# Statistics, splits and the first tiles of a two-block network taken in another order

## The diff under test

At a layer norm the sums of the second half are taken earlier, the mean and the variance are separate steps (mean behind the second tile of the first half, variance behind the third), and the square root's work for the second half stands among the first half's tiles. For RMS norms the second half's sum stands behind the fourth tile. At the start, the first weight unit is loaded and split in two parts, after the first input tile, and the second unit behind the fourth tile; TensorE begins with the first unit alone. The delta heads' gate is multiplied in ahead of the norm, and VectorE makes the high half. The first recurrent gates' sigmoids stand ahead of the last tile's high half. The last two query units are made together, tile by tile, so that their inputs are overwritten as they are read. Some weight splits stand elsewhere: after a taken tile, and two units further ahead behind the RMS norms.

```diff
         def stat_dve(dve, n, m, v, y, mean):
             c = cols(v)
+            if mean and m == 7:
+                mean_dve(dve, n, v, y)
             if m:
                 dve.wait_ge(st_sq, (n, m, v))
                 if m > 1:
                     dve.wait_ge(st_s2, (n, *earlier(m - 1, v)))
                 dve.e.tensor_tensor(S2[:, c], S2[:, c], TM[:, 6 + m % 2, c], ALU.add).then_inc(*st_s2.at((n, m, v)))
-            if mean and m == 7:
-                dve.wait_ge(st_s1, (n, 6, v))
-                dve.e.tensor_tensor(S1[:, c], S1[:, c], y[:, c], ALU.add).then_inc(*st_s1d.at((n, v)))
+
+        def mean_dve(dve, n, v, y):
+            c = cols(v)
+            dve.wait_ge(st_s1, (n, 6, v))
+            dve.e.tensor_tensor(S1[:, c], S1[:, c], y[:, c], ALU.add).then_inc(*st_s1d.at((n, v)))
...
+        def mean_pe(pe, n, v):
+            h, b = HALF[v], 5 + 2 * v
+            claim(pe, b)
+            pe.wait_ge(st_s1d, (n, v))
+            pe.e.matmul(PS[b][:, h], onesd, S1[:, h], start=True, stop=True).then_inc(*st_sum.at((n, v, 1)))
+            pe.until[b] = [(ln_c, (n, 7, v))]
+
         def stats_pe(pe, n, v, mean):
             h, b = HALF[v], 4 + 2 * v
-            if mean:
-                claim(pe, b + 1)
-                pe.wait_ge(st_s1d, (n, v))
-                pe.e.matmul(PS[b + 1][:, h], onesd, S1[:, h], start=True, stop=True).then_inc(*st_sum.at((n, v, 1)))
-                pe.until[b + 1] = [(ln_c, (n, 7, v))]
             claim(pe, b)
             pe.wait_ge(st_s2, (n, 7, v))
             pe.e.matmul(PS[b][:, h], onesd, S2[:, h], start=True, stop=True).then_inc(*st_sum.at((n, v, 2)))
             pe.until[b] = [(st_var, (n, v))] if mean else [(st_r, (n, v))]
+        def both_pe(pe, n, v):
+            mean_pe(pe, n, v)
+            stats_pe(pe, n, v, True)
...
+        def mean_end_act(act, n, v):
+            h, b = HALF[v], 5 + 2 * v
             act.wait_ge(st_sum, (n, v, 1))
-            act.e.activation(S1[:, h], PS[b + 1][:, h], ACT.Square).then_inc(*st_m2.at((n, v)))
+            act.e.activation(S1[:, h], PS[b][:, h], ACT.Square).then_inc(*st_m2.at((n, v)))
...
             def first(i):
                 if i == 2:
-                    stats_end_dve(dve, n, 0)
                     take(4, 1)
                     take(5, 1)
                     stat(4, 1)
                     stat(6, 1)
                 if i == 5:
                     take(7, 1)
+                    dve.wait_ge(x_mix, mixed(LN[n][2])(7, 1)[1])
+                    mean_dve(dve, n, 1, X[:, 7, :])
                 if i == 6:
-                    dve.wait_ge(x_mix, mixed(LN[n][2])(7, 1)[1])
-                    stat(7, 1)
+                    stat_dve(dve, n, 7, 1, X[:, 7, :], False)
+                if i == 8:
+                    stats_end_dve(dve, n, 1)
             def second(i):
-                if i == 2:
-                    stats_end_dve(dve, n, 1)
-                if i == 6:
+                if i == 9:
                     split_lo(dve, u0 + 4)
+            stats_end_dve(dve, n, 0)
...
+                if m == 5:
+                    mean_end_act(act, n, 1)
+                if m == 6:
+                    var_end_act(act, n, 1)
+
             def second(m):
-                if m == 1:
+                if m == 5:
                     split_hi(act, u0 + 4)
-            stats_end_act(act, n, 0, True)
+            mean_end_act(act, n, 0)
+            var_end_act(act, n, 0)
             stat(4, 1)
             stat(5, 1)
             layer_norm_act(act, n, 0, first)
-            stats_end_act(act, n, 1, True)
...
-                if (v, k) == (0, 1):
+                if (v, k) == (0, 1) and n < 4:
+                    mean_pe(pe, n, 1)
+                if (v, k) == (0, 2 if n < 4 else 3):
...
+                    sp.e.dma_start(RAW[:, 0, 0:512], D["hyb"][0, :, 0:512]).then_inc(*raw_first.at(0, 16))
+                    sp.e.dma_start(RAW[:, 0, 512:1024], D["hyb"][0, :, 512:1024]).then_inc(*raw[0].at(0, 16))
+                if m == 3:
...
         def start_act(act):
-            split_hi(act, 2)
             for m in range(8):
                 act.wait_ge(x_in[m], 0)
                 act.e.activation(XH[:, m, :], X[:, m, :], ACT.Copy).then_inc(*x_hi.at(("hyb", m)))
+                if m == 0:
+                    act.wait_ge(raw_first, 0)
+                    act.e.activation(WH[:, 0, 0:512], RAW[:, 0, 0:512], ACT.Copy).then_inc(*first_hi.at(0))
+                    act.wait_ge(raw[0], 0)
+                    act.e.activation(WH[:, 0, 512:1024], RAW[:, 0, 512:1024], ACT.Copy).then_inc(*w_hi.at(0))
+                    act.units = 1
+                if m == 3:
+                    split_hi(act, 2)
...
         def mix_out_dve(dve, name, n, take):
             for m, v in [(m, None) for m in range(4)] + LAST_FOUR[:4]:
+                take(m, v)
                 split_last(split_lo, dve, UNIT[name], m, 3)
-                take(m, v)
...
+                            if q == 0 and 0 < 2 * m + s < 3:
+                                split_lo(dve, up[2 * m + s] + 7)
...
             rms_add_on_dve(dve, n, 1, nothing)
             split_lo(dve, u0 + 5)
             squares_dve(dve, n)
+            split_lo(dve, u0 + 7)
...
-            run(beside(pe, us[:2], (0, 1), XHS, XLS, ready))
+            claim(pe, 0)
+            claim(pe, 1)
+            for i in range(12):
+                if i < 8:
+                    pe.wait_ge(*((first_lo, 0) if i < 4 else (w_lo, us[0])))
+                    pe.wait_ge(*ready[i])
+                    mm = three(pe, PS[0][:, :], us[0], i, XHS[i], XLS[i], i == 0, i == 7)
+                    if i == 7:
+                        mm.then_inc(*unit_done.at(us[0]))
+                if i > 3:
+                    k = i - 4
+                    pe.wait_ge(w_lo, us[1])
+                    mm = three(pe, PS[1][:, :], us[1], k, XHS[k], XLS[k], k == 0, k == 7)
+                    if k == 7:
+                        mm.then_inc(*unit_done.at(us[1]))
...
-            yield
-            act.wait_ge(pool, "y")
-            act.e.activation(XH[:, 4 + h, :], e_, ACT.Copy).then_inc(*x_hi.at(("hwo", 4 + h)))
...
             dve.wait_ge(act, "rs")
-            dve.e.scalar_tensor_tensor(e_, Q, vec("hnw"), c_, ALU.mult, ALU.mult).then_inc(*did.at("y"))
-            dve.wait_ge(x_hi, ("hwo", 4 + h))
+            dve.wait_ge(pool, "gated")
+            dve.e.scalar_tensor_tensor(e_, e_, vec("hnw"), c_, ALU.mult, ALU.mult).then_inc(*did.at("y"))
+            dve.wait_ge(did, "y")
+            dve.e.tensor_copy(XH[:, 4 + h, :], e_).then_inc(*did.at("hi"))
+            dve.wait_ge(did, "hi")
             dve.e.tensor_tensor(XL[:, 4 + h, :], e_, f32(XH[:, 4 + h, :]), ALU.subtract).then_inc(*x_lo.at(("hwo", 4 + h)))
...
-            pool.wait_ge(dve, "y")
+            pool.wait_ge(dve, ("oc", 3))
             pool.wait_ge(act_own, ("z", 3))
-            pool.e.tensor_tensor(e_, e_, Z[h], ALU.mult).then_inc(*did.at("y"))
+            pool.e.tensor_tensor(e_, Q, Z[h], ALU.mult).then_inc(*did.at("gated"))
...
-            x_split_act(act, 7)
             i = 0
             for half in range(2):
                 for which in range(2):
                     u = rwg[2 * half + which]
-                    split_hi(act, u + AHEAD)
+                    if i:
+                        split_hi(act, u + AHEAD)
                     for mo in range(4):
                         m, b = 4 * half + mo, i % 4
+                        if i == 2:
+                            x_split_act(act, 7)
+                            split_hi(act, u + AHEAD)
...
-        WQB_BANKS = (0, 1, 2, 3, 5, 7, 0, 1)
+        WQB_BANKS = (0, 1, 2, 3, 5, 7, 3, 5)
...
+            for k in range(8):
+                for u, b in zip(wqb[6:], WQB_BANKS[6:]):
+                    if k == 0:
+                        claim(pe, b)
+                        pe.wait_ge(w_lo, u)
+                    mm = three(pe, PS[b][:, :], u, k, XHS[k], XLS[k], k == 0, k == 7)
+                    if k == 7:
+                        mm.then_inc(*unit_done.at(u))
+                        pe.until[b] = [(ev_dve, u)]
+                if k < 7:
+                    mm.then_inc(*q_read.at(k))
...
+            def queries(i, u):
+                dve.wait_ge(unit_done, u)
+                dve.e.scalar_tensor_tensor(FQ[i], PS[WQB_BANKS[i]][:, :], 0.125, RS, ALU.mult, ALU.mult).then_inc(*ev_dve.at(u))
+
             for i, u in enumerate(UNIT["wqb"]):
                 split_for(split_lo, dve, UNIT["wqb"], i, 3)
-                dve.wait_ge(unit_done, u)
                 dve.wait_ge(st_r, (5, "x"))
-                dve.e.scalar_tensor_tensor(FQ[i], PS[WQB_BANKS[i]][:, :], 0.125, RS, ALU.mult, ALU.mult).then_inc(*ev_dve.at(u))
                 dve.e.scalar_tensor_tensor(GAINED[i], X[:, i, :], vec("kvn", i), RS, ALU.mult, ALU.mult).then_inc(*ln_c.at(("kvf", i)))
+                if i < 6:
+                    queries(i, u)
             for m in range(8):
+                if m == 7:
```

(80 more changed lines are left out.)

## What the kernel has to compute

```python
def first_block(x, ...):
    for layer in range(2):
        mix = hybrid_mixer(x, ...) if layer % 2 == 0 else recurrent_mixer(x, ...)
        x = layer_norm(DN_ALPHA * x + mix, ln1_g[layer], ln1_b[layer])
        x = layer_norm(DN_ALPHA * x + sqrelu_mlp(x, ...), ln2_g[layer], ln2_b[layer])
    return x

def layer_norm(x, g, b):
    mu = jnp.mean(x, axis=-1, keepdims=True)
    var = jnp.mean(jnp.square(x - mu), axis=-1, keepdims=True)
    return (x - mu) * lax.rsqrt(var + LN_EPS) * g + b

# end of the delta heads in hybrid_mixer
o_b = o_b * lax.rsqrt(jnp.mean(o_b * o_b, axis=-1, keepdims=True) + NORM_EPS) * norm_w
o_b = o_b * jax.nn.silu(z)

# second_block, per layer
h = h + rms_norm(mix, g[1])
h = h + rms_norm(conv_ffn(rms_norm(h, g[2]), ...), g[3])
# before its last mixer: q from rms_norm(h, g[0]); k, v and the forget gate from rms_norm(h, kv_norm)
```

## Baseline

| | |
|---|---|
| time, median of 3 runs | 2431.03 us (2428.58 to 2432.59) |
| profiled execution: time, span | 2429.11 us, 2427.3 us |
| TensorE busy, granted clock | 2352.5 us (97%), 0.994 |
| VectorE, ScalarE, GpSimd busy | 1402.7 us (58%), 1075.5 us (44%), 235.8 us (10%) |
| splitting one unit: ScalarE (L230), VectorE (L238), mean of each | 1036 ns, 1228 ns |
| TensorE's wait for the first sigmoids of the recurrent gates (L265 for L1991) | 2.0 us |

### One profiled run, no edit

How to read it: one execution, slowest core, us unless ns; L and a number is a source line. 1 busy time by engine, 2 the same in 40 slices (tenths; PEclk the granted TensorE clock), 3 DMA queues, 4 the chain that set the end, 5 groups by cost and what they waited for, 6 DMA issues and landing times.

```text
span 2427.3 us, 32539 instructions
## 1 busy us (share of the span) xinstructions
PE 2352.5 (97%) x13368; PEld 1965.1 (81%) x13368; DVE 1402.7 (58%) x2150; ACT 1075.5 (44%) x1851; POOL 235.8 (10%) x235
## 2 busy tenths in 40 slices
PE   8999899999999999999999999999999999999997
PEld 6777788888887888888977888888887779788886
DVE  6676564344486754433664677636485545776455
ACT  5646254233268453323355554434244555444341
POOL 0040220000021210000221011101000000011000
PEclk9999999999999999999999999999999999999999
DMA  5210122233222223222321222232221112322321
GB/s 198 87 44 3 36 79 96 96 98 101 88 91 93 88 89 100 97 96 96 102 70 56 78 85 96 97 100 97 80 96 62 36 53 70 105 96 97 102 88 61
DMA packets 59252, 206.32 MB, mean 85 GB/s; under 512 B 6704, under 2 KB 8800, under 8 KB 58976
## 3 DMA queue, kind: packets, MB, share of 16 engines
q1 hardware_dynamic: 58464, 201.35, 25.0%
q0 software_dynamic: 640, 2.89, 0.3%
HBM read 202.07 MB, written 2.10 MB: 84 GB/s over the span
## 4 chain that ended last, share of the span: by engine, by line
PE 43%; DVE 4%; ACT 2%; issue 1%; POOL 0%; DMA 0%; DVEq 0%; ACTq 0%; POOLq 0%
PE ps L265 12%; PE ps L267 12%; PE ps L266 12%; PE ps L2719 1%; DVE TM L580 1%; PE ps L314 1%; PE ps L2748 1%; PE ps L316 1%; PE ps L315 1%; PE ps L2732 1%; DVE WL L238 1%; DVE X L583 0%; ACT WH L230 0%; PE ps L809 0%; DVE XL L605 0%
## 5 line engine op out<-in xcount | busy, mean ns | idle before, releaser
L265 PE MATMUL ps<-XH,WH 128*128 128x512 f32 (+1 forms) x2120 | 802.5, 379 | 32.0 <-DVE XL L738 11.1
L266 PE MATMUL ps<-XL,WH 128*128 128x512 f32 (+1 forms) x2120 | 781.1, 368 | 0.0
L267 PE MATMUL ps<-XH,WL 128*128 128x512 f32 (+1 forms) x2120 | 780.9, 368 | 0.0
L238 DVE TENSOR_TENSOR WL<-RAW,WH 128x1024 fp32r<-128x1024 f32 (+1 forms) x382 | 467.8, 1228 | 247.7 <-ACT WH L230 246.7
L265 PEld LDWEIGHTS ps<-XH,WH 128*128 128x128 f32 x2120 | 402.0, 190 | 115.4 <-issue 19.9
L230 ACT ACTIVATE WH<-RAW 128x1024 fp32r<-128x1024 f32 (+1 forms) x382 | 391.2, 1036 | 158.4 <-DMA RAW<-in_w 124.8
L266 PEld LDWEIGHTS ps<-XL,WH 128*128 128x128 f32 x2120 | 402.0, 190 | 68.3 <-issue 5.5
L267 PEld LDWEIGHTS ps<-XH,WL 128*128 128x128 f32 x2120 | 401.7, 189 | 66.9
L265 PE MATMUL ps<-H,WH 128*128 128x512 f32 (+1 forms) x1200 | 431.8, 360 | 2.1 <-ACT AR L1991 2.0
L266 PE MATMUL ps<-H,WH 128*128 128x512 f32 (+1 forms) x1200 | 430.2, 359 | 0.0
L267 PE MATMUL ps<-H,WL 128*128 128x512 f32 (+1 forms) x1200 | 430.2, 358 | 0.0
(11 more groups left out here) (410 smaller groups left out, 2304.1 us busy)
## 6 DMA issues: line engine op xcount, KB each, us to landing
RAW<-in_w SPq DMA_DIRECT2D x128, 512.0 KB, 3.4
RAW<-in_up SPq DMA_DIRECT2D x88, 512.0 KB, 3.5
RAW<-in_dn SPq DMA_DIRECT2D x32, 512.0 KB, 3.4
RAW<-in_hyb SPq DMA_DIRECT2D x23, 512.0 KB, 3.5
RAW<-in_qkv SPq DMA_DIRECT2D x18, 512.0 KB, 3.5
RAW<-in_kvf SPq DMA_DIRECT2D x17, 512.0 KB, 3.5
RAW<-in_rin SPq DMA_DIRECT2D x16, 512.0 KB, 3.5
RAW<-in_dn SPq DMA_DIRECT2D x16, 384.0 KB, 3.0
```

Source lines behind the costliest of these rows:

```text
L238: dve.e.tensor_tensor(WL[:, s, 0:n], RAW[:, s, 0:n], f32(WH[:, s, 0:n]), ALU.subtract).then_inc(*w_lo.at(u))
L265: pe.e.matmul(out, wh, xh, start=first, stop=False)
L266: pe.e.matmul(out, wh, xl, start=False, stop=False)
L267: return pe.e.matmul(out, wl, xh, start=False, stop=last)
```

## Measured

The kernel now needs 1.6% less time.

The changed kernel takes 2392.22 us (2390.99 to 2393.73, 4 runs), the kernel before 2430.91 us beside it. The ratio is 0.9842, 95% interval [0.9825, 0.9859]: 38.7 us faster, more than twice what was forecast.

The account below looks back on a forecast made before the run. TensorE was taken to bound the kernel, busy 2352.5 of 2427.3 us, with only 75 us idle to return; terms 4.5 + 7 + 1.5 + 2 + 4 + 1.5 + 1.5 = 22 us, 16 to 17 kept, gave 2414 us, range 2405 to 2424.

Parts of the forecast that it names:

- the norms: At the four layer norms, earlier second-half statistics remove the stop between halves: 6 to 8 of 21 us, 7 in the sum.
- The discount: Over the whole kernel, some of the 22 us comes back as later waits for VectorE; 16 to 17 us are kept.
- the sums still need the last matmul's tile, and VectorE paces the tiles: At the four layer norms, the reason for counting only 6 to 8 us of the 21 us of waits.
- The delta heads: At their end a hop to GpSimd and one to ScalarE go: 2 of the 4.2 us.
- The splits further ahead: At TensorE's waits for split weights, splitting further ahead removes most of 4.9 us; 4 us in the sum.
- the queries: Making the queries tile by tile removes most of 2.1 us of waiting; 1.5 us in the sum.
- The reordered sigmoids: The sigmoids face a wait of about the same size as the queries': 1 to 2 us, 1.5 in the sum.
- At the start: First matmul near 6 instead of 11.14 with half a unit and tile 0 first: 4 to 5 us, 4.5 summed.
- late tiles: At the start, later input tiles arrive about as before and hold TensorE now and then: 4 to 5 us, not 5.
- At the end: The last sum of squares is waited for too; earlier additions there give about 1.5 us.
- The other side: Extra splits and reordered statistics delay tiles some 1 us at each of eight norms: about 2436 us; slower has chance 0.03.

## Afterwards

### Why the direction was right and the size was not

The forecast was 2414 us, 16 to 17 us won; 38.7 us were. The direction and the kind of cause held: TensorE bounds the kernel, its matmuls stayed the same, and the main cause of the gain is that its waits for the other engines went. In the profiled executions its idle time fell by 29.1 us, from 74.8 to 45.7, of the 35.4 us between their spans. Sizes failed in four places; the largest is the norms, forecast at 7 us, which gave 17.9.

- **The discount.** The terms summed to 22 us, and 5.5 us were taken off because "none of its work disappears", so that waits would come back a little later. Little did: the new waits behind the start are 1.2 us at the RMS norms and 0.6 us at the last gates. Putting single parts of the old order back cost 4.3 to 6.4 us each, 27.3 us for five of them, and in four of the five TensorE's waits there came back with about their old lengths. VectorE was busy 58% of the span, so that work moved out of a wait's way could find idle time to stand in.
- **The norms, 7 us forecast.** Four layer norms and the RMS norm behind the first feed-forward gave 6.3, 1.9, 4.9, 1.3 and 3.5 us, 17.9 in all, of which 3.4 us are work that two stretches at half clock had cost before. The step "the sums still need the last matmul's tile, and VectorE paces the tiles" was taken as a limit, and as such it failed: at the first norm VectorE took the last tile only 1.0 us after TensorE had ended it, because the tile before it stood behind a weight split of 1.23 us for which VectorE had itself waited, and ended the mean's sum 1.7 us later still, behind the last square. That the splits now stand behind the tiles was given no term of its own. With the splits put ahead of the tiles again, and all else as changed, waits of 1.6, 1.7 and 2.1 us came back at the three long places (2.8, 2.9 and 2.2 before), 5.9 us of time. The named part of the change, the second half's statistics among the first half's tiles, was worth about as much: put back, it cost 7.0 us at the four layer norms, as three short waits at each in place of one, and 4.5 us of the whole time.
- **The ends of stages.** The delta heads were counted at 2 of 4.2 us; all 4.2 us went, and putting their end back cost 6.4 us. The splits further ahead were counted at 4 us and cost 6.2 when taken out, the queries at 1.5 and cost 4.3. Each of these three losses holds the 1.7 us of at least one stretch at half clock. The reordered sigmoids were sized right: 1.4 us in the traces, for 1 to 2.
- **The clock, not counted at all.** The forecast took TensorE's idle time for all that could come back; a wait's length is not all that it costs. Behind five of the waits in the trace before, and once behind short waits, TensorE's granted clock was 0.5 for 3.4 us, the lower of its two levels (1.2 instead of 2.4 GHz), which is 1.7 us of work. After, 10.2 us in the middle of the span were at half clock in place of 20.5, which is 5.1 us of the 6.3 us by which TensorE's busy time fell. With matmuls that nobody reads put into six of the waits of the kernel before, the four stretches at half clock there went, though the waits ended when they had. The Trainium skill, "TensorE: Matmul & The Clock Gate", Part 1, has the clock depend on how busy TensorE has lately been. These runs agree: the clock held behind all six, where it had fallen behind four.

Two terms were too large. At the start, the first matmul was forecast near 6 us and came at 5.62, 5.5 us earlier, but only 2.5 us were kept, for 4.5 forecast. The step that failed is that late tiles would take back only half a us or so. TensorE waited 0.7 us for the second tile, whose transfer landed at 6.57, and 1.2 us for the fifth, which had landed at 10.66 but stood behind the second unit's split on VectorE until 12.24; and its full clock came 5.7 us after the first matmul in place of 3.8. At the end 1.5 us were forecast from earlier additions and nothing came: the wait of 2.8 us for the last sum of squares is the same in both kernels, and no run shows why.

The other side, tiles delayed by extra splits to 2436 us, did not come: the only new wait for a low half of weights is 0.6 us. The 2.9 us lost in the dilated attention go with the clock: the same wait of 2.1 us stands there before and after, and 6.8 us at half clock followed it in the profiled execution of the changed kernel, none in that of the one before.

### What to carry to other kernels

Where one engine bounds a kernel and the engines that feed it are half idle, a wait that a reordering removes can be counted without a discount for the work that only moves; what the clock loses behind a wait comes on top, here 1.7 us at some and nothing at others. At a wait for a small sum, read what the waited engine did just before: here it was work for a later stage, set ahead of the sum's inputs in its fixed order. A gain at the first instruction is kept only as far as the transfers and engines that feed the next ones keep up: 2.5 of 5.5 us here.

### What the runs showed of the hardware

A wait of TensorE of little over 2 us can be followed by 3.4 us at half clock, and whether it is changes from one profiled execution to the next; as one was taken of each kernel, the runs don't say whether the order of work or chance decides it. In the kernel before the clock fell behind waits of 2.45, 2.78, 2.44, 2.15 and 2.13 us and held behind 2.90, 2.44, 2.10 and 2.04; it also fell once at the forget gates, behind waits of 0.7 us. The same 2.1 us in the dilated attention had it fall in three of the eight profiled executions, twice for 3.4 us and once for 6.8, and hold in the others. So a part of a difference of 2 to 5 us between two such kernels can be clock alone.

The start varies likewise: with the same order of work there, the full clock came at 11.4 us in the changed kernel and at 17 us in two that differ from it only at the norms, one with the splits ahead of the tiles again, one with the old order of the statistics. Their matmuls stood 1.9 us later at 20 us. Why it came later was not tried.
